# GpSimd forms own gates and keys head by head and sums the samples' states in a hybrid decoder layer

## Chip, cores and metric

The kernel runs on the 8 cores of one Trainium2 chip, the same program on each, every core with its own 64 rows of the prompt and its own window before them, four of them also with two samples each. The metric is device time in microseconds of the slowest core. Engines are called by their names or as the profile does: PE is TensorE, DVE is VectorE, ACT is ScalarE, POOL is GpSimd, SP is SyncE's DMA queue.

## The reference, cut

One decoder layer, for a prompt of 512 rows and for 8 samples of one row that carry a state:

```
f  = lb + (1 - lb) * sigmoid(xn @ w_f)           # forget gates, 8 heads of 128
kk = 1 - f;  qh = silu(xn @ w_q);  vh = xn @ w_v
S  = f * S + kk (outer) vh ;  o = qh @ S         # HGRN2, chunked over the prompt
xc = causal_conv(xn @ w_lx) ;  h = rglru(xc)     # second branch, a linear scan
out_a = (rmsnorm(o) * silu(xn @ w_og)) @ w_pa
out_b = (gelu(xn @ w_ly) * h) @ w_pb
x = x + rmsnorm((sigmoid(ga) * out_a + sigmoid(gb) * out_b) @ w_o)
x = x + rmsnorm((silu(gate) * up) @ w_fo)        # SwiGLU
```

For a sample the state is taken one step: new S[b, h] = f[b, h] * S[b, h] + kk[b, h] (outer) vh[b, h], with f and kk a column per key channel. It is an output, and the sample's o is read from it.

## The kernel before

All weights come as 77 **units** of 128 x 2048 float32 (1 MB), in the order in which TensorE needs them. A unit is split into a high and a low part so that three quick matmuls stand for one exact one: ScalarE copies it to the rounded `high` in two pieces of 1024 columns (`high`, L541), and `low` = unit - high is a subtraction on VectorE in the same two pieces (`make_low`, L337). TensorE starts unit u only when its low is counted full in `lo_ready` (`unit_in`). Places for high and low turn over every three units, so ScalarE's high(u + 3) waits until TensorE has used unit u (`used`).

Three stages matter here. In the **main stage** (units 4 to 11, two slots each, `main(i)`) TensorE forms the recurrence's inputs and the heads' forget gates for the whole window; VectorE's `forget_in(h)` scales a head's sums out of the bank, ScalarE's `forget(h)` takes the tanh, VectorE's `decays(h)` makes the decays of the 448 rows before the core's own. The last 64 columns (own rows) and the first two (samples) go into F apart. In the **row stage** (`U_Q` = 12 to 43: q at 12, og at 16 = `U_OG`, ly at 20 = `U_LY`, ga at 24 = `U_GA`, gb, pb, pa, w_o) the 66 own rows go through four units of each weight. The FFN follows from 44.

At own rows, the order of every engine is written by hand: a loop over units in which each unit's high, low or matmuls come first or last, and dictionaries `side` and `urgent` say what else stands at which unit. Within the row stage VectorE and TensorE also pass seven levels of a score back and forth: `score(i)` on TensorE after units 20 to 26, `scale(i)` and `take(i)` on VectorE (L1066 to L1085).

Around the change:

- `own_forget` (ScalarE, L619) takes the tanh of F for all heads at once after slot 17; `own_keys` (GpSimd, L444) then forms FO, KO, FS and kss (gates and keys of own rows and of samples) in six instructions and raises `own_ready`.
- GpSimd spreads the samples' value rows over all partitions by a DMA (L502) into VBC, `outer(p)` on ScalarE (L720) scales two heads of VBC by kss at units 17 to 20, and `sample_states(p)` on VectorE (L1095) forms S * f + VBC at units 18 to 21 in four instructions each.
- From unit 18 to 43 GpSimd takes the first 320 columns of each low (`pool_cols`, POOL_COLS). The low counts as full when both engines have done their part. Between its lows it zeroes QZ (L510) and issues DMAs (L515, L516).

Of the kernel before, what the change touches and what calls it, by code (L numbers as in the profile page):

```python
# [28 lines left out]
P = 128  # L29
# [7 lines left out]
NS = 2  # L37
# [37 lines left out]

OUTER0, SCORE0 = U_Q + 5, U_OG + 4
END_STATES = U_FFN + 7
# [50 lines left out]
def pool_cols(u):  # L128

    return POOL_COLS if U_Q + 6 <= u < U_FFN else 0  # L130

# [49 lines left out]
def decoder(nc, wts, w0_in, xt_in, xo_in, prm_in, gw_in, later_in, first_in, gains_in, ident_in, masks_in, shg_in,  # L181
            v_rows, y_out, hg_p, hg_s, tail_out):
    with ExitStack() as ctx:
# [256 lines left out]
        def _(eng):  # L440
            cp, tt = eng.tensor_copy, eng.tensor_tensor
            ch = Chain(eng, E("pool_order"))

            def own_keys():  # L444

                eng.wait_ge(E("f_own"), 1)
                A, c = lbp[:, 0:NH], lbp[:, NH:2 * NH]
                ch.link(tt(heads(FO), heads(FO), per_head(c, OWN), MUL))
                ch.then_wait(tt(FS, FS, per_head(c, NS), MUL))
                ch.link(tt(kss[:], per_head(c, NS), FS, SUB))  # L450
                ch.link(tt(heads(KO), per_head(c, OWN), heads(FO), SUB))
                tt(FS, FS, per_head(A, NS), ADD)
                tt(heads(FO), heads(FO), per_head(A, OWN), ADD).then_inc(E("own_ready"), 1)

# [28 lines left out]
            def carried(n):  # L483
# [5 lines left out]
                   xp[:, SEQ + CW - 1:NX].rearrange("p (b j) -> p b j", j=CW)[:, :, 1:CW]).then_inc(E("tail_ready"), 1)  # L489

            for k in range(KT):
                own_rows(k)
            eng.wait_ge(E("v_evac"), 8)
            eng.dma_start(v_rows, V[0:NS, 0, :]).then_inc(E("v_rows_out"), 16)
            for n in range(KT):
                carried(n)

            eng.wait_ge(E("v_rows_out"), 16)
            eng.wait_ge(E("tail_ready"), KT)
            eng.wait_ge(E("gates_done"), KT)  # L500
            eng.wait_ge(E("m1_ready"), KT)
            eng.dma_start(VBC, v_rows.partition_broadcast(P)).then_inc(E("vbc_in"), 16)  # L502
            own_keys()
            for u in range(U_Q + 2, U_FFN):
                low(u)
                if u == U_OG + 3:

                    used(eng, U_Q - 1)
                    eng.wait_ge(E("s0_evac"), 2)
                    eng.memset(QZ, 0.0).then_inc(E("qz_zeroed"), 1)  # L510
                if u == U_LY + 2:

                    eng.wait_ge(E("h_ready"), KT - 2)
                    eng.wait_ge(E("s0_done"), NH)
# [21 lines left out]
        def _(eng):  # L536
# [60 lines left out]
            def forget(h):  # L597
                eng.wait_ge(E("fp_ready"), h + 1)
                act(TH[:, 0:PRE], TH[:, 0:PRE], AF.Tanh, scale=0.5).then_inc(E("th_ready"), 1)

# [15 lines left out]
            def own_forget():  # L616
                for b in range(2):
                    eng.wait_ge(E(f"fp_free{b}"), NH // 2)
                act(F[:], F[:], AF.Tanh, scale=0.5).then_inc(E("f_own"), 1)  # L619

# [43 lines left out]
            def slot(i):  # L664
                if head(i - 3) is not None:
                    keys_turned(head(i - 3))
                if head(i - 4) == NH // 2 - 1:
                    start_states(0)
                if lru_pair(i - 4) is not None:
                    roots(lru_pair(i - 4))  # L670
                if lru_block(i - 3) is not None:
                    gates(lru_block(i - 3))
                if i == SLOTS - 1:
                    high(U_Q + 2)
                if lru_block(i - 1) is not None:
# [8 lines left out]
                if i == SLOTS + 1:  # L684
                    own_forget()

# [26 lines left out]
            def outer(p):  # L713

                if p == 0:
                    eng.wait_ge(E("vbc_in"), 16)
                    eng.wait_ge(E("own_ready"), 1)
                for h in (2 * p, 2 * p + 1):
# [114 lines left out]
            for p in range(NH // 2):  # L833
                side.setdefault(OUTER0 + p, []).append(lambda p=p: outer(p))
            for u in range(U_Q, U_FFN):
# [37 lines left out]
        def _(eng):  # L873
# [203 lines left out]
            def take(i):  # L1077

                if i == 0:
# [6 lines left out]
                                    banks[2 + i % 2][0:OWN, 0:SEQ // 2].rearrange(v, b=b)).then_inc(E("d_take"), 1)  # L1086

            def sample_states(p):
                if p == 0:
                    eng.wait_ge(E("ss_in"), 16)  # L1090
                    eng.wait_ge(E("own_ready"), 1)
                eng.wait_ge(E("outer_done"), p + 1)
# [187 lines left out]
        def _(eng):  # L1280
# [56 lines left out]
            def main(i):  # L1337
# [360 lines left out]
```

## Time and profile before

| what | us |
|---|---|
| median of the runs (388.75 to 388.9) | 388.83 |
| the profiled execution | 389.46 |
| its span, slowest core (core 5) | 387.7 |
| spans of the eight cores | 386.4 to 387.7 |

The profiled execution is 0.63 us above the median, and 1.8 us of it lie outside the span. All times of rows are microseconds from the span's start on core 5, where no other core is named. A row of the timeline tells start, length (of the whole row, where several instructions are merged), engine, line, operation, tiles and how often; in brackets stands how long the engine idled before it and what ended that.

### The profile page before, as it was taken

How to read it: one execution, taken by the hardware profiler on the slowest of the kernel's cores; microseconds unless marked ns; L12 is line 12 of the kernel's file. 1: busy time of each engine (PE TensorE's matmuls, PEld its weight loads, DVE VectorE, ACT ScalarE, POOL GpSimd, SP SyncE). 2: the span in 40 equal slices, each digit the busy share in tenths (PEclk: the TensorE clock that was granted, in tenths of full speed). 3: DMA queues.
4: the chain of work that ended last, by engine and by line, in shares of the span. 5: the costliest groups of instructions: out<-in, count | busy, mean ns of one | idle time of the engine just before them, and what ended most of it. 6: DMA issues, size and time to landing. Idle time of an engine off the chain costs nothing. (4 is left out here: it accounts for less than half of the span.)

```text
span 387.7 us, 5050 instructions; the slowest of 8 cores (386.4 to 387.7 us)
## 1 busy us (share of the span) xinstructions
PE 367.1 (95%) x1792; PEld 261.4 (67%) x1792; DVE 326.4 (84%) x504; ACT 265.5 (68%) x371; POOL 85.3 (22%) x106
## 2 busy tenths in 40 slices
PE   1999999999999999998989999999989999999993
PEld 1888878888888888865655658655555555565562
DVE  2897406699799699899999999999979999988983
ACT  4874441667472686379997996977777877778771
POOL 0008300101001001009648442377500000000010
PEclk9999999999999999999999999999979999999998
DMA  7997532202004920399999976999999999999840
GB/s 192 332 304 219 175 112 108 108 10 101 2 0 150 282 82 29 122 302 324 328 337 320 304 255 209 268 332 341 335 336 349 341 340 351 333 318 352 315 170 28
DMA packets 15075, 89.31 MB, mean 230 GB/s; under 512 B 2030, under 2 KB 2414, under 8 KB 4938
## 3 DMA queue, kind: packets, MB, share of 16 engines
q1 hardware_dynamic: 14266, 85.50, 66.0%
q0 software_dynamic: 784, 3.49, 3.0%
q8 instruction: 14, 0.23, 0.2%
q14 instruction: 11, 0.09, 0.1%
HBM read 87.08 MB, written 1.90 MB: 230 GB/s over the span
## 5 line engine op out<-in xcount | busy, mean ns | idle before, releaser
L337 DVE TENSOR_TENSOR wl<-raw,wh 128x1024 fp32r<-128x1024 f32 (+2 forms) x56 | 62.9, 1154 | 19.1 <-ACT wh L541 19.0
L541 ACT ACTIVATE wh<-raw 128x1024 fp32r<-128x1024 f32 (+1 forms) x56 | 53.1, 991 | 24.4 <-PE bank L1352 17.0
L1412 PE MATMUL bank<-wh,turned 128*66 128x512 f32 x168 | 54.6, 407 | 1.3 <-DVE turned L1189 0.8
L1352 PE MATMUL bank<-xgh,wh 128*128 128x512 f32 x96 | 39.3, 409 | 0.0
L1352 PE MATMUL bank<-xgh,wl 128*128 128x512 f32 x96 | 37.4, 390 | 0.0
L1352 PE MATMUL bank<-xgl,wh 128*128 128x512 f32 x96 | 37.4, 390 | 0.0
L1412 PEld LDWEIGHTS bank<-wh,turned 128*66 128x66 f32 x168 | 23.3, 142 | 17.5 <-issue 3.5
L1412 PE MATMUL bank<-wl,turned 128*66 128x512 f32 x84 | 33.9, 404 | 0.0
L1412 PE MATMUL bank<-whs,turned 128*66 128x512 f32 x104 | 32.6, 395 | 0.0
L337 DVE TENSOR_TENSOR wls<-raw,whs 128x1024 fp32r<-128x1024 f32 (+1 forms) x24 | 27.3, 1177 | 4.0 <-ACT whs L541 3.9
L541 ACT ACTIVATE whs<-raw 128x1024 fp32r<-128x1024 f32 x24 | 24.1, 1052 | 9.2 <-PE gix L1295 3.9
L487 POOL COPY tail<-conv_mem 128x3 f32<-128x3 f32 x8 | 4.5, 559 | 89.2 <-DVE conv_mem L994 74.1
L1412 PE MATMUL bank<-wh,xoh 128*66 128x512 f32 x52 | 21.3, 409 | 2.0 <-DVE wl L337 2.0
L337 DVE TENSOR_TENSOR wl<-late,wh 128x1024 fp32r<-128x1024 f32 (+1 forms) x18 | 21.4, 1227 | 0.5 <-ACT wh L541 0.5
L541 ACT ACTIVATE wh<-late 128x1024 fp32r<-128x1024 f32 x18 | 18.0, 1048 | 4.5 <-PE bank L1412 3.3
L1295 PE MATMUL bank<-wh,xgh 128*128 128x512 f32 x32 | 13.3, 417 | 8.2 <-DVE wl L337 8.2
L530 POOL DMA_DIRECT2D out_hg_s<-gw x1 | 0.6, 588 | 91.1 <-DMA raw<-in_wts 91.1
L1352 PEld LDWEIGHTS bank<-xgh,wl 128*128 128x128 f32 x96 | 18.0, 188 | 3.9
L1352 PEld LDWEIGHTS bank<-xgh,wh 128*128 128x128 f32 x96 | 18.0, 188 | 3.8 <-issue 0.2
L1352 PEld LDWEIGHTS bank<-xgl,wh 128*128 128x128 f32 x96 | 18.1, 188 | 3.8 <-issue 0.2
L1412 PEld LDWEIGHTS bank<-whs,turned 128*66 128x66 f32 x104 | 14.1, 137 | 9.5
L1412 PE MATMUL bank<-wh,xol 128*66 128x512 f32 x52 | 20.5, 394 | 0.0
(295 smaller groups left out, 960.1 us busy)
## 6 DMA issues: line engine op xcount, KB each, us to landing
raw<-in_wts SPq DMA_DIRECT2D x36, 1024.0 KB, 11.2
late<-in_wts SPq DMA_DIRECT2D x14, 1024.0 KB, 11.8
xt<-in_wts SPq DMA_DIRECT2D x13, 1024.0 KB, 12.4
V<-in_wts SPq DMA_DIRECT2D x7, 1024.0 KB, 13.6
vv<-in_wts SPq DMA_DIRECT2D x3, 1024.0 KB, 14.5
xt<-in_xt SPq DMA_DIRECT2D x8, 256.0 KB, 7.3
raw<-in_w SPq DMA_DIRECT2D x8, 256.0 KB, 7.4
spare<-in_wts SPq DMA_DIRECT2D x2, 1024.0 KB, 7.5
```

The source lines that it names most:

```text
L337: return eng.tensor_tensor(l[:, c0:c1], raw_unit(u)[:, c0:c1], h[:, c0:c1].bitcast(F32), SUB)
L487: cp(tail[:, n, 3:6], xp[:, SEQ:SEQ + CW - 1])
L530: eng.dma_start(hg_s, SS).then_inc(E("out"), 16)
L541: act(split_halves(u)[0][:, c0:c1], raw_unit(u)[:, c0:c1], AF.Copy).then_inc(E("hi_ready"), 1)
L1295: o = mm(banks[4 * hf + t], x[:, k, cols], w[:, kk * 512:(kk + 1) * 512], start=k == 0 and n == 0, stop=k == KT - 1 and n == 2)
L1352: o = mm(main_bank(i), w[:, cols], x[:, k], start=k == 0 and n == 0, stop=k == KT - 1 and n == 2)
L1412: o = mm(bank[0:M], x[:, k], w[:, kk * width:(kk + 1) * width], start=start and kk == 0 and n == 0, stop=stop and kk == 3 and n == 2)
```

## The change

Four parts. First, `forget_in` scales all 512 columns of a head into TH in one instruction, `forget` takes their tanh, and GpSimd's `own_keys(h)` forms the head's own and sample columns of FO, KO, FS, kss from TH in four instructions with per-partition scalars; the next `forget_in` waits for it, since TH is one buffer. `own_forget` goes, and the DMA that spreads the value rows is issued just ahead of head 7's `own_keys`. Second, the samples' states are summed on GpSimd, two heads at a time in two instructions of 512 columns. Third, `outer` stands at units 19, 21, 22 and 24. Fourth, GpSimd takes its 320 columns of the lows from unit 25 on only, after the states and the two DMAs.

```diff
-OUTER0, SCORE0 = U_Q + 5, U_OG + 4
+SCORE0 = U_OG + 4
+OUTER_AT = (U_OG + 3, U_OG + 5, U_OG + 6, U_LY + 4)
+LOWS_BY_POOL = U_GA + 1
...
-    return POOL_COLS if U_Q + 6 <= u < U_FFN else 0
+    return POOL_COLS if LOWS_BY_POOL <= u < U_FFN else 0
...
+            def own_keys(h):
+
+                eng.wait_ge(E("th_ready"), h + 1)
+                eng.wait_ge(E("c4_ready"), 1)
+                A, c, nc_ = (lbp[:, i * NH + h:i * NH + h + 1] for i in range(3))
+                eng.tensor_scalar(FO[:, h * OWN:(h + 1) * OWN], TH[:, PRE:SEQ], c, A, MUL, ADD)
+                eng.tensor_scalar(head_keys(h), TH[:, PRE:SEQ], nc_, c, MUL, ADD)
+                eng.tensor_scalar(FS[:, h], TH[:, 0:NS], c, A, MUL, ADD)
+                eng.tensor_scalar(kss[:, h], TH[:, 0:NS], nc_, c, MUL, ADD).then_inc(E("own_ready"), 1)
+
+            def sample_states(p):
+                if p == 0:
+                    eng.wait_ge(E("ss_in"), 16)
+                    eng.wait_ge(E("own_ready"), NH)
+                eng.wait_ge(E("outer_done"), p + 1)
+                pair = slice(2 * p, 2 * p + 2)
+                s = SS[:, :, pair]
+                f = FS[:, pair].rearrange("p h b -> p b h").unsqueeze(3).to_broadcast([P, NS, 2, P])
+                ch.then_wait(tt(s, s, f, MUL))
+                tt(s, s, VBC.rearrange("p b (h v) -> p b h v", h=NH)[:, :, pair], ADD).then_inc(E("ss_ready"), 1)
...
-            for n in range(KT):
-                carried(n)
...
-            own_keys()
-            for u in range(U_Q + 2, U_FFN):
+            for i in range(SLOTS):
+                if lru_block(i) is not None:
+                    carried(lru_block(i))
+                else:
+                    if i == SLOTS - 1:
+                        spread_values()
+                    own_keys(head(i))
+
+            used(eng, U_Q - 1)
+            eng.wait_ge(E("s0_evac"), 2)
+            eng.memset(QZ, 0.0).then_inc(E("qz_zeroed"), 1)
+            for p in range(NH // 2):
+                sample_states(p)
+            for u in range(U_GA, U_FFN):
                 low(u)
-                if u == U_OG + 3:
...
-                if u == U_LY + 2:
+                if u == U_GA:
 
                     eng.wait_ge(E("h_ready"), KT - 2)
                     eng.wait_ge(E("s0_done"), NH)
                     eng.dma_start(XO, xo_in).then_inc(E("xo_in"), 16)
...
             def forget(h):
                 eng.wait_ge(E("fp_ready"), h + 1)
-                act(TH[:, 0:PRE], TH[:, 0:PRE], AF.Tanh, scale=0.5).then_inc(E("th_ready"), 1)
+                act(TH, TH, AF.Tanh, scale=0.5).then_inc(E("th_ready"), 1)
...
-                act(F[:], F[:], AF.Tanh, scale=0.5).then_inc(E("f_own"), 1)
...
-                side.setdefault(OUTER0 + p, []).append(lambda p=p: outer(p))
+                side.setdefault(OUTER_AT[p], []).append(lambda p=p: outer(p))
...
-                tt(TH[:, 0:PRE], ps[:, 0:PRE], R[:, 0:PRE], MUL).then_inc(E("fp_ready"), 1)
-                tt(FO[:, h * OWN:(h + 1) * OWN], ps[:, PRE:SEQ], R[:, PRE:SEQ], MUL)
-                tt(FS[:, h], ps[:, 0:NS], R[:, 0:NS], MUL).then_inc(E(f"fp_free{h % 2}"), 1)
+                if h:
+                    eng.wait_ge(E("own_ready"), h)
+                tt(TH, ps, R[:], MUL).then_inc(E("fp_ready"), 1)
...
-                for h in (2 * p, 2 * p + 1):
-                    for b in range(NS):
-                        o = stt(SS[:, b, h], SS[:, b, h], FS[:, h, b:b + 1], VBC[:, b, cs(h)], MUL, ADD)
-                o.then_inc(E("ss_ready"), 1)
...
-                    eng.wait_ge(E(f"fp_free{i % 2}"), i // 4)
+                    eng.wait_ge(E("fp_ready"), 2 * (i // 4) - 1 + i % 2)
```

How the order moves, at three places. On GpSimd in the row stage before, from `own_keys` on (wl and wls are the lows; late, raw, V and xt are places where a unit waits):

```order
L453 TENSOR_TENSOR F<-F,lbp 128x512
L337 TENSOR_TENSOR wl<-late,wh 128x320 [waits hi_ready]
L337 TENSOR_TENSOR wls<-late,whs 128x320 [waits hi_ready]
L510 MEMSET late 128x1056 [waits s0_evac,unit_used]
L337 TENSOR_TENSOR wl<-raw,wh 128x320 [waits hi_ready] x2
L337 TENSOR_TENSOR wls<-raw,whs 128x320 [waits hi_ready]
L515 DMA vv<-in_xo 66x1024 [waits s0_done,h_ready]
L516 DMA V<-in_gains 66x1024
L337 TENSOR_TENSOR wl<-V,wh 128x320 [waits hi_ready]
L337 TENSOR_TENSOR wl<-xt,wh 128x320 [waits hi_ready]
L337 TENSOR_TENSOR wls<-late,whs 128x320 [waits hi_ready]
```

The last of these is unit 25. The same stretch of GpSimd now (gw holds the samples' states, conv_mem the scaled value rows):

```order
L454 TENSOR_SCALAR kss<-hgtmp,lbp 128x2
L525 MEMSET late 128x1056 [waits s0_evac,unit_used]
L464 TENSOR_TENSOR gw<-gw,F 128x2x256 [waits outer_done,own_ready,ss_in]
L465 TENSOR_TENSOR gw<-gw,conv_mem 128x2x256 [waits pool_order]
L464 TENSOR_TENSOR gw<-gw,F 128x2x256 [waits outer_done]
L465 TENSOR_TENSOR gw<-gw,conv_mem 128x2x256 [waits pool_order]
L464 TENSOR_TENSOR gw<-gw,F 128x2x256 [waits outer_done]
L465 TENSOR_TENSOR gw<-gw,conv_mem 128x2x256 [waits pool_order]
L464 TENSOR_TENSOR gw<-gw,F 128x2x256 [waits outer_done]
L465 TENSOR_TENSOR gw<-gw,conv_mem 128x2x256 [waits pool_order]
L534 DMA vv<-in_xo 66x1024 [waits s0_done,h_ready]
L339 TENSOR_TENSOR wls<-late,whs 128x320 [waits hi_ready]
```

Unit 25's 320 columns stand behind all four pairs of state sums and both DMAs; the seven lows ahead of it are gone.

On ScalarE at unit 24, before (wh is the high of unit 26, L701 the gelu of ly's second half, L647 to L652 the decay of the recurrence's block 6):

```order
L541 ACTIVATE wh<-late 128x1024 [waits unit_used,raw_in12]
L541 ACTIVATE wh<-late 128x1024
L701 ACTIVATE late<-bank,rr 66x512 [waits unit_used]
L647 ACT_TABLE_LOAD [waits act_order]
L647 ACTIVATE xt<-vv,c 128x514 [waits gate_evac]
L648 ACTIVATE vv<-vv,c 128x514
L652 ACTIVATE a<-xt 128x514 [waits act_order,v_ready]
L541 ACTIVATE wh<-raw 128x1024 [waits unit_used,raw_in0]
```

And now, at the same unit:

```order
L560 ACTIVATE wh<-late 128x1024 [waits unit_used,raw_in12]
L560 ACTIVATE wh<-late 128x1024
L713 ACTIVATE late<-bank,rr 66x512 [waits unit_used]
L661 ACT_TABLE_LOAD [waits act_order]
L661 ACTIVATE xt<-vv,c 128x514 [waits gate_evac]
L662 ACTIVATE vv<-vv,c 128x514
L666 ACTIVATE a<-xt 128x514 [waits act_order,v_ready]
L732 ACTIVATE conv_mem<-conv_mem,kss 128x128 x4
L560 ACTIVATE wh<-raw 128x1024 [waits unit_used,raw_in0]
```

The last `outer` (L732) comes behind high(26), the gelu and the decay, where its four instructions stood at unit 20 before.

On VectorE around units 20 to 23, before (L1095 are the samples' states, L1066 to L1085 the score's scales and takes):

```order
L337 TENSOR_TENSOR wl<-raw,wh 128x704
L337 TENSOR_TENSOR wl<-raw,wh 128x1024
L1095 SCALAR_TENSOR_TENSOR gw<-gw,F,conv_mem 128x128 x4
L337 TENSOR_TENSOR wls<-raw,whs 128x704
L337 TENSOR_TENSOR wls<-raw,whs 128x1024
L1095 SCALAR_TENSOR_TENSOR gw<-gw,F,conv_mem 128x128 x4
L1066 TENSOR_TENSOR late<-late,F 128x512
L1080 COPY_PREDICATED AT<-masks,bank 64x512
L337 TENSOR_TENSOR wl<-V,wh 128x704
L337 TENSOR_TENSOR wl<-V,wh 128x1024
L1095 SCALAR_TENSOR_TENSOR gw<-gw,F,conv_mem 128x128 x4
```

And now:

```order
L339 TENSOR_TENSOR wl<-raw,wh 128x1024 x4
L339 TENSOR_TENSOR wls<-raw,whs 128x1024 x2
L1078 TENSOR_TENSOR late<-late,F 128x512
L1092 COPY_PREDICATED AT<-masks,bank 64x512
L339 TENSOR_TENSOR wl<-V,wh 128x1024 x2
```

The states have left VectorE, and its lows of units 18 to 24 are whole, two pieces of 1024 columns each.

## Rows read from the trace of the kernel before

**Rows 1.** The page, part 1: TensorE's busy time and share of the span.

```profile
PE 367.1 (95%) x1792; PEld 261.4 (67%) x1792; DVE 326.4 (84%) x504; ACT 265.5 (68%) x371; POOL 85.3 (22%) x106
```

**Rows 2.** Waits of TensorE, its own line of lows: total us, times, longest.

```profile
PE bank L1412 <- DVE wl L337: 2.0, 2, 1.6
```

**Rows 3.** Timeline of TensorE: first matmuls of units 15, 23, 25, 29, 36, and scores.

```profile
177.18 0.44 PE L1412 MATMUL bank<-wh,xoh 128*66 128x512 f32 x1 [1.56 <-DVE wl L337]
...
200.91 1.12 PE L1442 MATMUL bank<-late,KO 128*64 128x32 f32 x16 [1.46 <-DVE late L1066]
...
205.51 1.12 PE L1442 MATMUL bank<-late,KO 128*64 128x32 f32 x16 [0.57 <-DVE KO L1075]
206.56 0.44 PE L1412 MATMUL bank<-wh,xoh 128*66 128x512 f32 x1
...
209.90 1.12 PE L1442 MATMUL bank<-late,KO 128*64 128x32 f32 x16 [0.37 <-DVE KO L1075]
...
214.93 0.44 PE L1412 MATMUL bank<-whs,xoh 128*66 128x512 f32 x1
...
229.58 0.44 PE L1412 MATMUL bank<-wh,xoh 128*66 128x512 f32 x1 [0.40 <-DVE wl L337]
...
257.64 0.65 PE L1412 MATMUL bank<-wh,turned 128*66 128x512 f32 x2 [0.54 <-DVE late L1146]
```

**Rows 4.** Timeline of VectorE: lows, a 512-column product out of a bank, head 7, states.

```profile
145.76 0.68 DVE L993 TENSOR_TENSOR conv_mem<-bank,R 128x512 f32<-128x512 f32 x1
...
160.69 2.36 DVE L337 TENSOR_TENSOR whs<-spare,wls 128x1024 fp32r<-128x1024 f32 x2
...
169.82 0.62 DVE L960 TENSOR_TENSOR hgtmp<-bank,R 128x448 f32<-128x448 f32 x1
...
170.56 0.68 DVE L1013 SCALAR_TENSOR_TENSOR xt<-xt,conv_mem 128x514 f32<-128x514 f32 x1
...
173.93 3.20 DVE L337 TENSOR_TENSOR wl<-raw,wh 128x1024 fp32r<-128x1024 f32 x2
...
191.21 1.84 DVE L1095 SCALAR_TENSOR_TENSOR gw<-gw,F,conv_mem 128x128 f32<-128x128 f32 x4
```

**Rows 5.** Timeline of GpSimd: own_keys, a DMA issue, lows of units 23 and 24.

```profile
176.01 1.19 POOL L449 TENSOR_TENSOR F<-F,lbp 128x16 f32<-128x16 f32 x1
...
181.46 2.02 POOL L453 TENSOR_TENSOR F<-F,lbp 128x512 f32<-128x512 f32 x1
...
196.18 0.60 POOL L515 DMA_DIRECT2D vv<-in_xo  x1
...
198.97 0.88 POOL L337 TENSOR_TENSOR wl<-V,wh 128x320 fp32r<-128x320 f32 x1 [1.66 <-ACT wh L541]
202.08 4.33 POOL L337 TENSOR_TENSOR wl<-xt,wh 128x320 fp32r<-128x320 f32 x1 [2.23 <-ACT wh L541]
```

**Rows 6.** Timeline of ScalarE: tanh of head 6, an outer, unit 24's work.

```profile
165.59 0.56 ACT L599 ACTIVATE hgtmp<-hgtmp 128x448 f32<-128x448 f32 x1
...
196.64 1.30 ACT L720 ACTIVATE conv_mem<-conv_mem,kss 128x128 f32<-128x128 f32 x4
...
209.63 2.01 ACT L541 ACTIVATE wh<-late 128x1024 fp32r<-128x1024 f32 x2 [2.58 <-PE bank L1412]
211.54 0.67 ACT L701 ACTIVATE late<-bank,rr 66x512 f32<-66x512 f32 x1
...
215.68 2.00 ACT L541 ACTIVATE wh<-raw 128x1024 fp32r<-128x1024 f32 x2
```

**Rows 7.** Windows, core 5: us, busy and count of PE, PEld, DVE, ACT, POOL; PEclk; DMA.

```profile
285.00:291.80 6.80, 6.00 (x18) 3.33 (x17) 5.41 (x9) 5.63 (x11) 0.00 (x0) 0.50 1.02 346
291.80:300.00 8.20, 8.20 (x39) 4.88 (x38) 7.29 (x9) 6.39 (x8) 0.00 (x0) 1.00 0.99 352
```

**Rows 8.** The same view on core 0, around its lower clock.

```profile
286.40:290.00 3.60, 3.30 (x8) 1.92 (x9) 3.11 (x5) 3.07 (x6) 0.00 (x0) 0.53 0.97 303
290.00:300.00 10.00, 10.00 (x46) 6.00 (x45) 9.03 (x12) 8.88 (x13) 0.00 (x0) 1.00 1.01 356
```

More of the change, by code:

```diff
@@ L442, in _ @@
             ch = Chain(eng, E("pool_order"))
[L444 to L453, printed above, removed]
+            def own_keys(h):
[16 more added lines that the diff above has]
+                tt(s, s, VBC.rearrange("p b (h v) -> p b h v", h=NH)[:, :, pair], ADD).then_inc(E("ss_ready"), 1)
             def low(u):
@@ L489, in carried, with spread_values @@
                    xp[:, SEQ + CW - 1:NX].rearrange("p (b j) -> p b j", j=CW)[:, :, 1:CW]).then_inc(E("tail_ready"), 1)
+            def spread_values():
+                eng.wait_ge(E("v_rows_out"), 16)
+                eng.wait_ge(E("tail_ready"), KT)
+                eng.wait_ge(E("gates_done"), KT)
+                eng.wait_ge(E("m1_ready"), KT)
+                eng.dma_start(VBC, v_rows.partition_broadcast(P)).then_inc(E("vbc_in"), 16)
             for k in range(KT):
@@ L494, in _ @@
             eng.dma_start(v_rows, V[0:NS, 0, :]).then_inc(E("v_rows_out"), 16)
-            for n in range(KT):
-                carried(n)
[L498 to L502, printed above, removed]
-            own_keys()
-            for u in range(U_Q + 2, U_FFN):
-                low(u)
-                if u == U_OG + 3:
-                    used(eng, U_Q - 1)
-                    eng.wait_ge(E("s0_evac"), 2)
-                    eng.memset(QZ, 0.0).then_inc(E("qz_zeroed"), 1)
-                if u == U_LY + 2:
+            for i in range(SLOTS):
[11 more added lines that the diff above has]
+            for u in range(U_GA, U_FFN):
+                low(u)
+                if u == U_GA:
                     eng.wait_ge(E("h_ready"), KT - 2)
@@ L614, in own_values @@
                 act(V[0:OWN, 3], V[OWN:P, 3], AF.Copy).then_inc(E("own_values"), 1)
-            def own_forget():
-                for b in range(2):
-                    eng.wait_ge(E(f"fp_free{b}"), NH // 2)
-                act(F[:], F[:], AF.Tanh, scale=0.5).then_inc(E("f_own"), 1)
             def sample_rows(n):
@@ L683, in slot @@
                     hidden(lru_block(i - 6))
-                if i == SLOTS + 1:
-                    own_forget()
             def silu_half(u0, hf, dst, signal):
@@ L716, in outer @@
                     eng.wait_ge(E("vbc_in"), 16)
-                    eng.wait_ge(E("own_ready"), 1)
+                    eng.wait_ge(E("own_ready"), NH)
                 for h in (2 * p, 2 * p + 1):
@@ L1064, in scale @@
                 if i == 1:
-                    eng.wait_ge(E("own_ready"), 1)
+                    eng.wait_ge(E("own_ready"), NH)
                     tt(QP, QP, FO, MUL).then_inc(E("d_level"), 1)
@@ L1086, in take @@
                                     banks[2 + i % 2][0:OWN, 0:SEQ // 2].rearrange(v, b=b)).then_inc(E("d_take"), 1)
[L1088 to L1092, printed above, removed]
-                for h in (2 * p, 2 * p + 1):
-                    for b in range(NS):
-                        o = stt(SS[:, b, h], SS[:, b, h], FS[:, h, b:b + 1], VBC[:, b, cs(h)], MUL, ADD)
-                o.then_inc(E("ss_ready"), 1)
             def gated_hidden():
@@ L1230, in _ @@
             urgent = {U_GB: [lambda: recurrences(KT // 2 - 1)]}
-            for p in range(NH // 2):
-                side.setdefault(OUTER0 + 1 + p, []).append(lambda p=p: sample_states(p))
             for i in range(LEVELS):
@@ L1432, in score @@
                 if i == 0:
-                    eng.wait_ge(E("own_ready"), 1)
+                    eng.wait_ge(E("own_ready"), NH)
                     eng.wait_ge(E("qp_ready"), 1)
@@ L1520, in _ @@
                 for hf in range(2):
-                    free = {0: (E(f"fp_free{hf}"), NH // 2), 1: (E("q_rows"), hf + 1), 2: (E("og_rows"), hf + 1),
+                    free = {0: (E("fp_ready"), NH - 1 + hf), 1: (E("q_rows"), hf + 1), 2: (E("og_rows"), hf + 1),
                             3: (E("ly_rows"), hf + 1), 4: (E("ga_rows"), hf + 1), 5: (E("gb_rows"), hf + 1),
```

## The prediction

> **What bounds the kernel now.** Read first the page's busy line, then TensorE's waits, then TensorE's timeline, because a change that moves work between helpers is worth only what TensorE waits for. TensorE is busy 95% of the span [rows 1]. In the main stage it records no wait at all, so instructions that leave VectorE there are worth nothing by themselves. In the stretch that the change touches, its waits are few: 1.56 us ahead of unit 15, for that unit's low, 1.46, 0.57 and 0.37 us ahead of the scores after units 21, 22 and 23, for VectorE's scales, and 0.40 and 0.54 us later, at units 29 and 36 [rows 3]; the list of waits holds the same 1.6 as its longest for a low [rows 2]. So the stage is near a balance: VectorE runs without a gap but is late by a few microseconds in all. The most that any relief of VectorE can give here is the sum of these waits, 4.9 us, 1.3% of the time. What can be lost is not bounded in that way, since TensorE waits for whoever brings a unit's low last, and from unit 25 on one of these is GpSimd.
>
> **The main stage.** Per head, three VectorE instructions become one of 512 columns. The three hold VectorE from 169.82 to 170.56, 0.74 us; a product of 512 columns out of a bank takes 0.68 [rows 4]. That is 0.1 us per head or less, under work that TensorE does not wait for. The new wait, `forget_in(h)` for `own_keys(h - 1)`, queues decays, convolution and lows behind it on VectorE. It is tightest at head 7: head 6's tanh ends at 166.15 [rows 6] and VectorE comes to head 7 at 169.82 [rows 4], so GpSimd has 3.7 us for four tiny instructions. The nearest rows are instructions of 16 columns at 1.19 us beside VectorE [rows 5], so 4.8 us at worst and a wait of 1.1 us; with the first two starting at once, none. I take none, and keep 1.1 for the range. `own_ready` itself is full sooner than at 183.5, where own_keys ended before [rows 5], and nothing is gained by it: `outer` and the scores come later anyway.
>
> Head 7's decays and the low of unit 15 end the wait at unit 15. That low takes 3.20 us, against 2.36 for such a pair alone [rows 4]: GpSimd's six own_keys instructions run beside it. They are gone from there, so 0.84 us comes back; the longer tanh (512 columns for 448) takes 0.1 of it. I take a lead of 0.7 us for TensorE at unit 15, with 0 and 0.84 as bounds.
>
> **Units 18 to 24.** VectorE loses 16 instructions of states (a four takes up to 1.84 us [rows 4]) and gains 7 x 320 columns of lows: 2.36 us for 2048 columns [rows 4] makes 0.37 us each, 2.6 in all. ScalarE's `outer` moves back, so it is not late either. With that the three waits for scales go: 1.46 + 0.57 + 0.37 = 2.4 us [rows 3]. It is bounded by 0 from below, since GpSimd's states now collide with VectorE's subtractions; I take 2.4. TensorE would then be ready for unit 25 at 214.93 - 0.7 - 2.4 = 211.8 [rows 3].
>
> **Unit 25, the new wait.** GpSimd's share of unit 25's low stands behind all state sums, and the last of these behind the last `outer`, which ScalarE now does at the end of its unit 24. Step by step. High(26) starts when TensorE has used unit 23, at 209.63 before [rows 6]; with the lead of 0.7 + 1.46 + 0.57 = 2.7 us by then, at 206.9. High(26), the gelu and the decay run up to 215.68, 6.05 us [rows 6], and the outer takes 1.30 [rows 6]: it is done at 206.9 + 7.35 = 214.25. This is already past 211.8. Then GpSimd does two instructions of 512 columns, two DMA issues and the 320 columns. No row shows a state sum on GpSimd. The nearest is a product of 512 columns with a broadcast operand, 2.02 us; from below, 320 columns at 0.88 make 1.41, from above, 320 columns at 4.33 make 6.9 [rows 5]. I take 2.02, the row of that size. The sum is 2 x 2.02 + 2 x 0.60 + 0.88 = 6.1 us [rows 5], since VectorE will be idle by the end, waiting for the score that follows unit 25. TensorE gets unit 25 at 220.4 instead of 214.93: 5.5 us later than before, after idling 8.6 us. With 1.41 it would be 4.3 us, with 6.9 it would be 15.
>
> Here the Trainium skill says, in "GPSIMD Engine Reference", section "Performance versus the Vector engine", that an addition of two tensors of 2048 columns takes 4497 ns on GpSimd and 2293 on VectorE, and that elementwise work belongs on VectorE. Scaled to 512 columns that would be 1.12 us, an estimate from that page, and the sum would be 1.8 us less; the rows are dearer, and they are taken. The rule speaks against this change, and the trace agrees that a column costs more there: 0.88 us for 320 columns is 2.8 ns each [rows 5], 2.36 for 2048 on VectorE 1.2 [rows 4].
>
> **The clock.** In the one stretch of the trace where TensorE starves between matrices, near 285 us, the granted clock falls to 0.50, the lower of its levels of 2.4 and 1.2 GHz, and stays there after work resumes. On core 5, 18 matmuls then take 6.00 us of busy time where 39 take 8.20 afterwards [rows 7]: 18 x 0.21 = 3.8, so 2.2 us are lost. On core 0, 8 take 3.30, against 46 in 10.00 [rows 8]: 1.6 us lost. An idle stretch of 8.6 us should bring the same. I add 2.0 us, with 0 and 2.2 as bounds.
>
> **After unit 25.** TensorE is late, so VectorE and ScalarE have caught up: the 0.40 at unit 29 and the 0.54 at unit 36 [rows 3] should go, 0.9 us. The cover is the stall itself; if VectorE falls back again by unit 36, half of it stays. GpSimd's other lows follow at once and are ready before TensorE, which is slow at first. The DMAs of xo and of the final gain leave GpSimd some 22 us later and are wanted only after w_o. On SP, the DMAs of units that take over places of unit 25 and later wait for their lows, so they start as much later as TensorE needs them later.
>
> **Sum.** +5.5 + 2.0 - 0.9 = +6.6 us against the profiled execution's 389.46 makes 396.1; that execution lies 0.63 above the median of 388.83, so the time predicted is 395.4 us, 1.7% slower than before. About 2%, 7.8 us or a time of 396.6, is what a measurement of this kernel can tell from no change.
>
> **Rivals.**
>
> 1. GpSimd is starved. Its 320 columns of unit 24 took 4.33 us while VectorE ran subtractions and scales back to back, where 0.88 did for unit 23 [rows 5]. If each of the last two state sums takes 4.33, unit 25 comes 4.6 us later still, at 400.0 us: slower than before by 2.9%. It decides from 2.6 us per sum on, where the time passes 396.6. For it: VectorE still has low 27 and a variance to do at that time. Against: it runs dry soon after, as TensorE gives it no score. The skill's same page, section "Specifications", has GpSimd share its ports into SBUF with VectorE, with contention where VectorE has two inputs from SBUF; the 4.33 against 0.88 agrees.
>
> 2. The clock does not fall, or is back at once: 395.4 - 2.0 = 393.4 us. For it: the fall near 285 came in a stretch with several waits in a row. Against: it is the only long thin stretch of the row stage, and it showed on cores 5 and 0 alike.
>
> 3. The cover holds: GpSimd's share of unit 25 is there by 211.8, because its chain is shorter than the rows say. Then TensorE keeps its lead of 3.1 and the 0.9: 389.46 - 0.63 - 4.0 = 384.8 us, faster than before, by 1.0%. For it: each part of the move does relieve VectorE. Against: the order alone, as ScalarE reaches the last outer 7.35 us after unit 23 is used, while TensorE needs only unit 24 and two scores, some 5.0 us by the old rows (unit 23 starts at 206.56, is used by 209.6, and unit 25 starts at 214.93, less the 0.37 waited [rows 3, 6]).
>
> **How the numbers follow.** The forecast has 0.50, rival 1 0.26, rival 2 0.15, rival 3 0.07, and 0.02 is left for something faster that I do not see. Around 395.4 the bounds of the sums (1.41, the lead, the clock) reach from 392 to 398, so a fifth of the forecast's own chance, 0.10, lies past 396.6. Slower by over 2% is 0.26 + 0.10 = 0.36, faster by over 2% 0.02, the rest, 0.62, within 2%. The range for 8 in 10 goes from 391.0 to 400.0: it leaves out rival 3 and the upper part of rival 1.
>
> **What would show it.** Right: TensorE waits some 8 us ahead of unit 25 with GpSimd's low as what ended it, and nothing ahead of the scores after units 21 to 23; the outer at unit 24 ends near 214; the two last state sums take about 2 us each; the granted clock is 0.5 for a few microseconds after 220; the low of unit 15 takes some 2.4 us. Wrong: if TensorE still waits for scales (then GpSimd's sums slow VectorE), if a `forget_in` waits for `own_keys`, if unit 25 starts before 217, or if the wait at unit 25 is short because TensorE comes to it late.

## The result and the profile after

The changed kernel takes 395.75 us, median of 11 runs (394.99 to 399.86), where the kernel before took 389.61 beside it: a ratio of 1.0188, 95% interval 1.0154 to 1.0222. The profiled execution took 394.99 us, its slowest core (core 5) 393.2. The spans say the same: the median core's span, taken for each execution and then over the executions, is 392.9 us against 387.25 for the kernel before beside e1 to e4, 5.7 us more. In 5 of 12 executions one or two cores end 3 to 5 us behind the others and set the time (398.3 to 399.9 us); why stays open, but e2 shows a like case. In some executions of the kernel before and of the experiments from e5 on, cores of one die or both run at a lower clock: the ratios leave these out, though the medians do not, and e9 to e11, all of whose executions had it, are compared by cores 4 to 7.

TensorE's waits after the change (the releasing engine and line, then total us, times, longest), on core 5, beside which [rows 2, 3] stand:

```profile
PE bank L1412 <- POOL wls L339: 6.8, 1, 6.8
PE bank L1442 <- DVE KO L1087: 1.4, 1, 1.4
...
PE bank L1412 <- DVE wl L339: 0.7, 1, 0.7
PE bank L1412 <- DVE late L1148: 0.5, 1, 0.5
PE bank L1366 <- DVE hgtmp L995: 0.5, 1, 0.5
```

One wait is new and long, for GpSimd's share of a low. On this core the three waits for scales have become one of 1.4, the wait at unit 29 is gone, the one at unit 36 (0.5) is not, and head 7's keys bring a new one of 0.5. TensorE's timeline, unit 15, the score after unit 24 and unit 25 [rows 3]:

```profile
177.07 0.44 PE L1412 MATMUL bank<-wh,xoh 128*66 128x512 f32 x1 [0.72 <-DVE wl L339]
...
212.69 1.12 PE L1442 MATMUL bank<-late,KO 128*64 128x32 f32 x16 [1.41 <-DVE KO L1087]
220.65 0.69 PE L1412 MATMUL bank<-whs,xoh 128*66 128x512 f32 x1 [6.85 <-POOL wls L339]
221.14 0.63 PE L1412 MATMUL bank<-whs,xol 128*66 128x512 f32 x1
...
224.13 0.50 PE L1412 MATMUL bank<-wls,xoh 128*66 128x512 f32 x1
224.47 0.40 PE L1412 MATMUL bank<-whs,xoh 128*66 128x512 f32 x1
224.70 0.39 PE L1412 MATMUL bank<-whs,xol 128*66 128x512 f32 x1
```

TensorE is done with the score at 212.69 + 1.12 = 213.81 and gets unit 25 at 220.65, 5.72 us later than before. The starts of the next nine matmuls lie 3.82 us apart in all; at the later pace of 0.23 they would take 2.1, so 1.7 us are lost. The windows of core 5 (us, busy and count of PE, PEld, DVE, ACT, POOL, then PEclk, DMA) show the lower of the two clock levels from the idle stretch on, until the ninth matmul of unit 25:

```profile
212.60:214.00 1.40, 1.12 (x16) 1.01 (x16) 1.40 (x4) 1.31 (x4) 0.00 (x0) 1.00 1.07 345
214.00:217.00 3.00, 0.00 (x0) 0.00 (x0) 3.00 (x4) 3.00 (x6) 2.14 (x2) 0.52 0.94 380
217.00:220.60 3.60, 0.00 (x0) 0.00 (x0) 3.60 (x5) 1.01 (x2) 3.59 (x5) 0.50 0.52 139
...
220.60:224.60 4.00, 3.95 (x10) 2.29 (x11) 2.03 (x4) 0.63 (x1) 2.11 (x2) 0.53 0.58 201
224.60:230.00 5.40, 5.40 (x45) 3.47 (x44) 3.58 (x6) 3.17 (x4) 1.02 (x1) 1.00 0.72 258
```

Where the fall begins differs by core. On core 0 the granted clock is already 0.59 from 213.25 to 213.60 us, while the score (212.40 to 213.59) still runs: there it falls ahead of the idle stretch, behind the score's wait of 1.42. On core 6 it is back at full when TensorE runs dry, and falls again at 216, within the idle stretch.

What GpSimd did: own_keys of head 7 (L451 to L454), two of its four pairs of sums (L464 product, L465 addition), a DMA issue and the low of unit 25 [rows 5]:

```profile
173.02 1.25 POOL L451 TENSOR_SCALAR F<-hgtmp,lbp 128x64 f32<-128x64 f32 x1
174.26 2.85 POOL L452 TENSOR_SCALAR KO<-hgtmp,lbp 128x64 f32<-128x64 f32 x1
177.10 3.41 POOL L453 TENSOR_SCALAR F<-hgtmp,lbp 128x2 f32<-128x2 f32 x1
180.49 3.42 POOL L454 TENSOR_SCALAR kss<-hgtmp,lbp 128x2 f32<-128x2 f32 x1
...
200.14 6.79 POOL L464 TENSOR_TENSOR gw<-gw,F 128x512 f32<-128x512 f32 x1 [3.38 <-ACT conv_mem L732]
207.01 1.81 POOL L465 TENSOR_TENSOR gw<-gw,conv_mem 128x512 f32<-128x512 f32 x1
...
214.78 1.04 POOL L464 TENSOR_TENSOR gw<-gw,F 128x512 f32<-128x512 f32 x1 [2.57 <-ACT conv_mem L732]
215.90 1.44 POOL L465 TENSOR_TENSOR gw<-gw,conv_mem 128x512 f32<-128x512 f32 x1
217.28 0.60 POOL L534 DMA_DIRECT2D vv<-in_xo  x1
...
218.41 2.19 POOL L339 TENSOR_TENSOR wls<-late,whs 128x320 fp32r<-128x320 f32 x1
```

The last pair starts when ScalarE's last outer ends, at 214.70; from there to unit 25 GpSimd works without a pause. ScalarE's rows [rows 6], high(26) and that outer:

```profile
207.39 2.01 ACT L560 ACTIVATE wh<-late 128x1024 fp32r<-128x1024 f32 x2 [0.36 <-PE bank L1412]
...
213.44 1.26 ACT L732 ACTIVATE conv_mem<-conv_mem,kss 128x128 f32<-128x128 f32 x4
```

VectorE's timeline [rows 4], forget_in of head 7, the low of unit 15, and at 206.47 the low of unit 25 with the scale behind it, while GpSimd works on the sums of the second and third pair:

```profile
170.46 0.69 DVE L974 TENSOR_TENSOR hgtmp<-bank,R 128x512 f32<-128x512 f32 x1 [0.32 <-POOL kss L454]
...
174.67 2.35 DVE L339 TENSOR_TENSOR wl<-raw,wh 128x1024 fp32r<-128x1024 f32 x2
...
206.47 3.44 DVE L339 TENSOR_TENSOR wls<-late,whs 128x704 fp32r<-128x704 f32 x2
209.83 1.26 DVE L1085 TENSOR_TENSOR late<-late,tot 128x256 f32<-128x256 f32 x1
211.01 1.28 DVE L1086 TENSOR_TENSOR tot<-tot 128x64 f32<-128x64 f32 x1
```

Two scale instructions take 1.26 and 1.28 us here. The third instruction of this scale, behind them, ends the score's wait of 1.41: GpSimd's sums are late themselves and, as e6 will show, make VectorE late too.

### The profile page after: what moved, and what is told of

Read it like the earlier page. It is cut to its first block, busy times and chain, and to the rows that moved or that the text cites. A ratio compares the mean times of both kernels' runs of the same rounds, so it can differ in the third digit from the quotient of the medians.

```text
span 393.2 us, 5058 instructions; the slowest of 8 cores (391.9 to 393.2 us)
## 1 busy us (share of the span) xinstructions
PE 367.8 (94%) x1792; PEld 261.8 (67%) x1792; DVE 323.8 (82%) x472; ACT 265.5 (68%) x370; POOL 106.1 (27%) x133
## 4 chain that ended last, share of the span: by engine, by line
PE 81%; DVE 6%; issue 5%; ACT 3%; POOL 2%; DMA 1%; DVEq 0%; SPq 0%; ACTq 0%; POOLq 0%
PE bank L1412 33%; PE bank L1352 19%; PE gra L1560 8%; PE bank L1295 6%; PE gra L1295 3%; PE gix L1295 3%; DVE wl L339 2%; PE bank L1442 1%; PE gix L1390 1%; PE gra L1390 1%; PE bank L1377 1%; DMA xt<-in_xt 1%; ACT wh L560 1%; PE gra L1467 1%; POOL wls L339 1%
## 5 line engine op out<-in xcount | busy, mean ns | idle before, releaser
L339 DVE TENSOR_TENSOR wl<-raw,wh 128x1024 fp32r<-128x1024 f32 (+2 forms) x56 | 62.0, 1138 | 18.5 <-ACT wh L560 18.3
L1412 PE MATMUL bank<-wh,turned 128*66 128x512 f32 x168 | 53.7, 402 | 1.4 <-DVE turned L1191 0.9
L339 DVE TENSOR_TENSOR wls<-raw,whs 128x1024 fp32r<-128x1024 f32 (+1 forms) x24 | 28.4, 1225 | 5.3 <-ACT whs L560 5.2
L451 POOL TENSOR_SCALAR F<-hgtmp,lbp 128x64 f32<-128x64 f32 x8 | 11.4, 1423 | 53.8 <-ACT hgtmp L618 53.7
L339 DVE TENSOR_TENSOR wl<-late,wh 128x1024 fp32r<-128x1024 f32 (+1 forms) x18 | 20.2, 1160 | 0.6 <-ACT wh L560 0.6
L1412 PE MATMUL bank<-wls,turned 128*66 128x512 f32 x52 | 20.4, 393 | 0.0
L1412 PE MATMUL bank<-wl,xoh 128*66 128x512 f32 x52 | 20.4, 393 | 0.0
```

The lines of the kernel that those rows point to most:

```text
L339: return eng.tensor_tensor(l[:, c0:c1], raw_unit(u)[:, c0:c1], h[:, c0:c1].bitcast(F32), SUB)
L451: eng.tensor_scalar(FO[:, h * OWN:(h + 1) * OWN], TH[:, PRE:SEQ], c, A, MUL, ADD)
L1412: o = mm(bank[0:M], x[:, k], w[:, kk * width:(kk + 1) * width], start=start and kk == 0 and n == 0, stop=stop and kk == 3 and n == 2)
```

## The experiments

Three questions: is it GpSimd's queue that sets unit 25, and which part of it; does the clock cost what was said; and why is so little left of VectorE's relief?

**e1, GpSimd's lows only from unit 28.** VectorE makes the lows of units 25 to 27 whole.

```diff
-LOWS_BY_POOL = U_GA + 1
+LOWS_BY_POOL = U_GA + 4
```

> GpSimd takes its columns of the lows from unit 28 instead of 25; all else as changed. Theory (TensorE starves at unit 25 for GpSimd's share, which stands behind the last state sums): the wait of 6.8 us at unit 25 and the fall of the clock behind it are gone, the waits for scores stay about as in the changed kernel (1.4), so TensorE starts unit 25 near 214 as before the change and the time is 387 to 390 us, ratio 0.995 to 1.002. Rival (the loss is that GpSimd's sums slow VectorE on their common ports): the sums are as they were and VectorE has 0.4 us more per low, so the time stays at 394 us or above, ratio over 1.01.

Measured: 391.13 us (389.85 to 391.73), above the 390 expected at most, ratio 1.0032 (1.0014 to 1.0049). The wait of 6.8 is gone, so unit 25 was late for GpSimd's share and for nothing else. Some 4.6 us return and not more, and the kernel is still 0.3% slower than the kernel before: two waits ahead of scores remain, 2.3 us together on its slowest core.

**e2, the last outer one unit sooner.**

```diff
-OUTER_AT = (U_OG + 3, U_OG + 5, U_OG + 6, U_LY + 4)
+OUTER_AT = (U_OG + 3, U_OG + 5, U_OG + 6, U_LY + 3)
```

> The last outer stands at unit 23, ahead of high(26), the gelu and the decay, so it ends about 6 us sooner. If ScalarE's late outer alone sets unit 25 (as the prediction had it), TensorE's wait of 6.8 falls to about 1 and the time to 388 to 390 us. If GpSimd is also behind (its sums of the second pair took 8.6 us in the changed kernel and the third ended only at 212.2), the last pair starts at 212.2 instead of 214.8 and only some 2.6 us of the wait go: 392 to 393.5 us, ratio 1.007 to 1.011.

Measured: 392.74 us (391.94 to 394.63), ratio 1.0088 (1.0060 to 1.0115). About half returns; TensorE still waits at unit 25, 0.4 us on core 6 and 1.8 on core 0. So the last outer holds GpSimd back, and once it is sooner GpSimd's own backlog does. Core 6 ends 2.7 us behind core 5 here, for other reasons: 1.4 of it stand at 288 us, where its first low had come 1.7 later, and the rest is a longer fall of the clock behind that.

**e4, the two DMA issues moved behind the low of unit 28.**

```diff
-                if u == U_GA:
+                if u == U_GA + 4:
```

> The two DMA issues of GpSimd stand behind its low of unit 28 instead of ahead of that of unit 25. Theory (every instruction of GpSimd between the last outer and that low is on the path): 1.1 us less, 394.5 us, ratio about 1.015. Rival (they lie beside the wait for a VectorE that holds the ports): no difference, 395.7.

Measured: 395.65 us (395.22 to 397.19), ratio 1.0154 (1.0123 to 1.0186); the median core span is 393.0 us against 392.9. Nothing came back. The low of unit 27 on VectorE and that of unit 25 on GpSimd, first in the changed kernel (core 5; GpSimd's row stands above), then in e4 (core 2):

```profile
217.87 2.01 DVE L339 TENSOR_TENSOR wl<-raw,wh 128x704 fp32r<-128x704 f32 x2
```

```profile
219.61 2.01 DVE L339 TENSOR_TENSOR wl<-raw,wh 128x704 fp32r<-128x704 f32 x2
219.04 3.30 POOL L339 TENSOR_TENSOR wls<-late,whs 128x320 fp32r<-128x320 f32 x1
```

GpSimd's low now starts 1.1 us sooner, right behind the sum, but takes 3.30 us instead of 2.19, and TensorE waits 6.84. In both kernels it ends 0.72 us after VectorE's low does (219.88 and 220.60; 221.62 and 222.34). So this starved low was not done sooner for being issued sooner; it ended behind VectorE's. On all eight cores of e4 and seven of the changed kernel it is the same; on core 6 of the changed kernel VectorE's low gave way instead (3.01 us) and GpSimd's took 1.48. The term of 1.2 us for the DMA issues was no term at all.

**e8, only the last pair of sums back on VectorE,** in the four instructions that stood there before the change.

```diff
-            for p in range(NH // 2):
+            for p in range(NH // 2 - 1):
                 sample_states(p)
...
+            for p in (NH // 2 - 1,):
+                side.setdefault(OUTER_AT[p] + 1, []).append(lambda p=p: sample_states(p))
```

> The changed kernel with the sums of the last two heads alone on VectorE, behind its low 27 and the variance at unit 25. Theory: GpSimd is then through with its sums at 212.2, issues the two DMAs by 213.4 and has its share of unit 25 by 214.3 to 215.6, where TensorE is ready at 213.8: the wait of 6.8 us shrinks to at most 1.8, and the time to 389.5 to 392 us. Rival: unit 25 was late for another reason (TensorE or ScalarE itself): 394 us or more, with the wait at unit 25 over 4 us.

Measured: 391.57 us, ratio 1.0047 (1.0032 to 1.0063). TensorE's wait for GpSimd, on the slowest core (core 0):

```profile
PE bank L1424 <- POOL wls L339: 1.1, 1, 1.1
```

So of the 6.8 us, nearly all stands behind the last pair: its outer, then its two instructions, then a low that meets VectorE.

**e3, 24 useless matmuls behind the score after unit 24.** They fill the idle stretch and write a bank that nobody reads.

```diff
+            def fill():
+                eng.wait_ge(E("gate_evac"), KT)
+                wide = xoh[:].rearrange("p k t -> p (k t)")[:, 0:512]
+                for k in range(24):
+                    mm(banks[6][0:M], xol[:, k % KT], wide, start=True, stop=True)
+            side[U_GA].append(fill)
```

> 24 matmuls of 512 columns without use (into a free bank, read by nobody) fill TensorE's wait ahead of unit 25, some 5.5 us of it; nothing else changes. Theory of the clock (the idling costs a stretch at the lower clock after it): the granted clock stays at 1.00 through 215 to 225, unit 25 takes 2.8 us instead of 4 to 5, and the time falls by 1.5 to 2 us to about 394 us, ratio about 1.013. Rival (the lower clock there costs nothing, as other engines set the pace behind unit 25): the time stays at 395.7, ratio 1.018.

Measured: 395.45 us (394.75 to 398.52), ratio 1.0157 (1.0111 to 1.0204), which settles nothing by itself, as one core decides each time. The median core span is 391.6 us against 392.9, 1.3 less. Windows of its slowest core (core 3):

```profile
210.00:213.60 3.60, 3.60 (x10) 1.91 (x10) 3.60 (x7) 3.50 (x5) 0.15 (x1) 0.53 1.06 373
213.60:220.00 6.40, 6.40 (x40) 4.04 (x39) 6.01 (x8) 4.35 (x8) 5.26 (x5) 1.00 0.36 125
220.00:226.00 6.00, 6.00 (x39) 3.75 (x37) 4.27 (x7) 2.58 (x4) 3.98 (x4) 1.00 0.94 234
```

Unit 25, at 221.00, now runs at the full clock. There is a fall on this core, but at 210, behind a wait of 1.64 us ahead of a score. On core 0 the fall comes behind a wait of 1.41 us, lies in the filler and is over by 217. The filler outlasts GpSimd's low, which is there at 220.05 on core 3 and 220.24 on core 0, where unit 25 starts at 221.00 and 220.49. So the idle stretch did cost clock behind unit 25, some 1.3 us net of what the filler holds back. A wait ahead of a score can be enough to start the fall; that it lasts past 220 is the idle stretch's doing.

**e6, e1 with the sums left out.**

```diff
-                ch.then_wait(tt(s, s, f, MUL))
-                tt(s, s, VBC.rearrange("p b (h v) -> p b h v", h=NH)[:, :, pair], ADD).then_inc(E("ss_ready"), 1)
+                cp(SS[:, 0, 2 * p, 0:1], SS[:, 0, 2 * p, 0:1]).then_inc(E("ss_ready"), 1)
```

> GpSimd's lows start at unit 28 as in e1, and the sums of the samples' states are left out (GpSimd copies one element per pair in their place), so the samples' states and what is read from them are not formed. Theory: what kept e1 at 391 us was that the sums and VectorE's two-input instructions slow each other; without them the waits of 1.6 to 2.0 and 0.75 us ahead of the scores and the fall of the clock behind them (some 7 slow matmuls, 1.5 us) go: 385 to 387.5 us, the scales take 0.41 us each again. Rival: VectorE is late because it makes the whole lows, without regard to the sums: the waits stay and the time is 389.5 to 391.5 us.

Measured: 387.35 us (387.26 to 388.87), ratio 0.9949 (0.9932 to 0.9966), 0.8% below e1. VectorE's low of unit 25 and the scale behind it, first in e1, then in e6, both on core 0:

```profile
206.47 3.76 DVE L339 TENSOR_TENSOR wls<-late,whs 128x1024 fp32r<-128x1024 f32 x2
210.15 1.26 DVE L1085 TENSOR_TENSOR late<-late,tot 128x256 f32<-128x256 f32 x1
211.33 1.29 DVE L1086 TENSOR_TENSOR tot<-tot 128x64 f32<-128x64 f32 x1
```

```profile
206.23 2.36 DVE L339 TENSOR_TENSOR wls<-late,whs 128x1024 fp32r<-128x1024 f32 x2
208.51 0.42 DVE L1081 TENSOR_TENSOR late<-late,tot 128x256 f32<-128x256 f32 x1
208.85 0.22 DVE L1082 TENSOR_TENSOR tot<-tot 128x64 f32<-128x64 f32 x1
```

The same rows, other durations. With the low of unit 22 in e1 and e6 (3.54 and 2.36) and the next scale (1.27 and 1.51 for 0.43 and 0.42), GpSimd's sums cost VectorE 1.18 + 1.40 + 0.84 + 1.07 + 0.84 + 1.09 = 6.4 us. Between 200 and 280 us e6 has no fall of the clock on any core, e1 has one on every core. One wait of 1.09 us is left ahead of a score, as VectorE's low of unit 27 waits for ScalarE.

**e7, e1 with all sums on VectorE.** As before the change, 16 instructions, four at the unit behind each outer; the first lines of the diff are GpSimd's, the last VectorE's.

```diff
-            for p in range(NH // 2):
-                sample_states(p)
...
+            for p in range(NH // 2):
+                side.setdefault(OUTER_AT[p] + 1, []).append(lambda p=p: sample_states(p))
```

> As e1 (GpSimd's lows from unit 28), but the sums are 16 instructions on VectorE again, four at a unit, behind the low of the unit after their outer (units 20, 22, 23, 25). VectorE gets some 6.4 us of work (1.84 + 1.73 + 1.75 + 1.12 for the four groups before the change) and loses the collisions (lows of 3.5 and 3.7 for 2.36 us, scales of 1.26 for 0.41). Theory: the two are about equal, as moving the sums to GpSimd gave VectorE next to nothing: 389.5 to 392.5 us. Rival: the relief by GpSimd is real, and VectorE is later by most of the 6.4 us: 394 us or more.

Measured: 390.05 us, ratio 1.0009 (0.9990 to 1.0027). Giving VectorE the work back costs nothing against e1 (1.0032). Two waits ahead of scores remain here too, 0.7 and 2.9 us on the slowest core, the longer one behind the last four sums. Four sums in VectorE's timeline, on the slowest core (core 6):

```profile
197.46 1.13 DVE L1105 SCALAR_TENSOR_TENSOR gw<-gw,F,conv_mem 128x128 f32<-128x128 f32 x4
```

Undisturbed a four takes 1.13 us, so the sixteen 4.5, less than the 6.4 that GpSimd's sums took from VectorE. Before the change a four took up to 1.84 [rows 4], while GpSimd made its share of a low.

**e5, the part of the main stage alone.** Sums on VectorE at units 18 to 21, GpSimd's lows from 18, as before.

```diff
-OUTER_AT = (U_OG + 3, U_OG + 5, U_OG + 6, U_LY + 4)
-LOWS_BY_POOL = U_GA + 1
+OUTER_AT = tuple(U_Q + 5 + p for p in range(4))
+LOWS_BY_POOL = U_Q + 6
...
```

> The part of the main stage alone: gates and keys head by head on GpSimd and the sooner spreading of the value rows; the sums are back on VectorE, outer at units 17 to 20, GpSimd's share of the lows from unit 18, as before the change. Theory: this part is worth the lead at unit 15 alone, which the changed kernel's trace shows as 1.0 + 0.85 between matmuls in place of 1.84 + 0.34, so 0.3 us: 388.3 to 389.8 us, a ratio of 0.996 to 1.001, and no wait of over 2 us ahead of unit 25. Rival: GpSimd's starved instructions (up to 3.4 us each for own_keys of head 7) delay what follows them, the first lows of the row stage: 391 us or more, with a wait on GpSimd at units 18 or 19.

Measured: 388.97 us, ratio 0.9982 (0.9972 to 0.9993): a gain of 0.7 us, small and sure, in place of 0.3. So the whole loss lies in the row stage. GpSimd's starved own_keys of head 7 hurt nobody: on core 2 they end at 183.6 us, and the first outer starts at 186.4.

**e9, e5 with GpSimd's lows from unit 28; e11, e5 with the last outer at unit 22 instead of 20; e10, both.** They are compared by the median span of cores 4 to 7, 387.8 us for the kernel before; these figures have no interval.

```diff
-LOWS_BY_POOL = U_Q + 6
+LOWS_BY_POOL = U_GA + 4
```

```diff
-OUTER_AT = tuple(U_Q + 5 + p for p in range(4))
+OUTER_AT = (U_Q + 5, U_Q + 6, U_Q + 7, U_LY + 2)
```

> As e5 (the main stage's part alone), with GpSimd's share of the lows from unit 28 instead of 18. Theory: a share of GpSimd beside VectorE gives VectorE little, since e5's trace has its 2 x 704 columns at 2.70 us beside GpSimd's share, where 2 x 1024 take 2.36 alone and 2 x 704 take 2.01 alone: 388.2 to 389.8 us, within 0.8 us of e5. Rival: the share is a relief of 0.35 us for each of ten lows, and the time is 391 us or more.

> As e5, with the last outer at unit 22 instead of 20 (ScalarE idles 2.3 us there, waiting for TensorE) and the last four sums on VectorE at unit 23 instead of 21. Theory: the wait of 1.43 us ahead of the score at unit 22 is made by these four instructions, 1.76 us ahead of the scale that it waits for; it goes, and a part of it (0.3 to 1.0 us) comes back at the score of unit 24: 387.6 to 388.9 us. Rival: it only moves: 389 to 390 us, with a wait over 1.2 us at unit 24.

> The edits of e9 and e11 together. Theory: their effects add, 387.4 to 389.4 us. Rival: without GpSimd's share VectorE has no room for the sums at unit 23, with a wait over 1.5 us ahead of the score at unit 24 or 25: 390 us or more.

Measured: 386.0 us for e9, 387.45 for e11, 385.6 for e10: 1.8, 0.35 and 2.2 less than before. e9 gains 1.1 us more than e5 does (0.7), more than was expected: GpSimd's share of these lows was not small relief but a burden. VectorE's pair of subtractions for unit 20's low, in e5 on core 2 (with GpSimd's share), then in e9 on core 5 (without):

```profile
188.78 2.71 DVE L339 TENSOR_TENSOR wl<-raw,wh 128x704 fp32r<-128x704 f32 x2 [0.64 <-ACT wh L560]
```

```profile
186.83 2.36 DVE L339 TENSOR_TENSOR wl<-raw,wh 128x1024 fp32r<-128x1024 f32 x2 [1.30 <-ACT wh L560]
```

VectorE takes longer for 1408 columns beside GpSimd than for 2048 alone. e11 fell: the wait moved (on core 5 1.0 us ahead of the score after unit 21 and 0.9 after unit 24), nearly as its rival has it. All three contain e5's part: over its 0.7, e9 gives 1.1 and e11 takes 0.35 away, but both together give 1.5, so the effects do not simply add, as theory had it; by these figures the later outer helps only where GpSimd makes no share of the lows. e10's rival, a wait of over 1.5 us, did not come, and TensorE's scores on core 5 have almost no wait:

```profile
202.46 1.12 PE L1454 MATMUL bank<-late,KO 128*64 128x32 f32 x16
206.43 1.12 PE L1454 MATMUL bank<-late,KO 128*64 128x32 f32 x16
210.69 1.12 PE L1454 MATMUL bank<-late,KO 128*64 128x32 f32 x16 [0.21 <-DVE KO L1087]
```

**e12, the kernel of e10 again.**

> The kernel of e10 once more, since one die ran at a lower clock in all runs of e9 to e11. On the other die the median core took 385.6 us in e10 where the kernel before took 387.8, so theory: 0.991 to 0.997 of the kernel before, faster than both kernels. Rival: the gain is lost where all eight cores run alike, as the slowest core decides: 0.998 or more.

Measured: of seven executions two count, 388.23 and 388.37 us, against 389.17 to 390.75 (six, median 389.64) for the kernel before beside it: 0.9965 by these two, inside what theory had, but without an interval. The slowest of cores 0 to 3 takes 384.1 to 386.6 us in all seven, and 386.8 to 388.4 in ten of eleven executions of the kernel before. In the profiled execution seven cores span 383.6 to 384.2 us, 3 less than before, and one 386.6, which had the longer fall of the clock near 285 that [rows 7] show. On some cores a part of the 3 us lies there: cores 0, 1 and 5 show no fall near 285, where all eight did before. So the version that keeps the main stage's part, leaves the sums on VectorE and gives GpSimd no lows before unit 28 is faster than both kernels by these executions, than the kernel before by 1.3 us.

## Why the prediction came out, step by step

- **The bound.** That TensorE's few waits, 4.9 us, are all that relief could give held: no kernel here gained more, 2.2 us even with the sums left out (e6).
- **Main stage, taken as nothing.** `forget_in(7)` waits 0.32 us (bound 1.1). Head 7's decayed keys come later by it, and TensorE waits 0.5 there. The low of unit 15 takes 2.35, as said, but not for the reason given: own_keys of head 7 stand beside it, and this time GpSimd gives way (3.41 us for two columns), so `own_ready` is full at 183.9, not sooner than before. That wait is 0.84 shorter; the net lead is 0.34 (0.11 by the rows, in an execution that is 0.22 us later at 165 us), not 0.7.
- **The three score waits, 2.4 us, said to go.** This step failed. They left, but one of 1.41 came at the score after unit 24 (on core 6 one of 1.59 at the score before it), so TensorE was ready for unit 25 at 213.81, not 211.8. The lower bound of the step, GpSimd's sums against VectorE's subtractions, was the likelier end: e1 against e6 show 6.4 us taken from VectorE. The prediction counted the relief of VectorE from the instruction list, named the collision as a bound and priced it on GpSimd's side alone.
- **ScalarE's chain.** High(26) at 207.39 (said 206.9), the last outer done at 214.70 (214.25). Held.
- **GpSimd's 6.1 us.** Measured 5.95 from the outer to unit 25, but by errors that cancel, so that this came out was luck: two sums 2.50 (said 4.04), the low 2.19 (said 0.88), and the DMA issues, 1.13, are not a term (e4). The low was priced for an idle VectorE; VectorE was at its low of unit 27 until 219.88. For a sum 1.04 and 1.44 were measured; the estimate of 1.12 us from the Trainium skill, "GPSIMD Engine Reference", section "Performance versus the Vector engine", was nearer than the row taken. The row of 2.02 was itself one beside VectorE's subtractions.
- **Unit 25.** 220.65 (said 220.4); the wait 6.85 (said 8.6).
- **The clock.** 1.7 us lost (said 2.0); e3 returns 1.3. Rival 2 fell. The idle stretch brings the fall on core 6, as said; on core 0 the score's wait had already begun it, and the idle stretch prolongs it.
- **Given back later, 0.9.** The 0.40 at unit 29 went, the 0.54 at unit 36 stayed, so 0.4.
- **Not foreseen.** In the profiled execution the fall near 285 is shorter on core 5 (8 slow matmuls for 14), 1.3 us to the good. Its length differs between cores and executions in all kernels here. The sum is then 5.72 + 1.7 - 0.4 - 1.3 = 5.7, and the span is 5.5 longer. The base was off too: the 0.63 taken off rests on two runs with a median of 388.83, and beside the changed kernel the kernel before took 389.61. The difference forecast is 6.6 us, the one measured 6.1.
- **Rivals.** Starvation is real (6.79 us for one product, 3.4 for two columns), but of the last two sums and VectorE's scale it was the scale that gave way (1.27 and 1.48 us for instructions that took 0.41 before); it was the low behind the sums that starved. The cover did not hold, as ScalarE's order alone had it.

## What to carry to other kernels

Before elementwise work goes from VectorE to GpSimd, price the collision on both engines: here 4.5 us of VectorE's work, once moved, cost VectorE 6.4 us in slower neighbours (e1 against e6), and the share of lows that looked like help was better taken back. Then look for the last thing in the new engine's queue that TensorE waits for, and follow it back through every in-order engine ahead of it (here ScalarE's last outer); the starved low of e4 ended no sooner for an earlier issue.

## What the hardware showed that was not expected

- GpSimd beside VectorE's back-to-back subtractions: a product of 512 columns takes 6.79 us where 1.04 does, and an instruction of two columns 3.41. The Trainium skill, "GPSIMD Engine Reference", section "Specifications", tells of contention with VectorE instructions that have two inputs in SBUF; the traces agree, and the price falls on both: VectorE's scale goes from 0.42 to 1.26 us, its pair of lows from 2.36 to 3.76.
- Which of the two gives way changes: the product of 200.14 gave way to six microseconds of VectorE's work, and then VectorE's low gave way to GpSimd's sums. In the changed kernel, e1, e2, e3 and e8 some cores had the long wait at one score and some at the next, in one execution; in e4 all eight had it at the same.
- The clock fell behind a single wait ahead of a score, of 1.8 us in e1 and of 1.41 in e3 (core 0), but not behind 1.46 in the kernel before [rows 3] nor behind 1.74 on core 6 of e1; the length of the wait alone does not tell. Where a fall meets slack it delays nothing: on core 6 of the changed kernel TensorE is slow from 209 to 212.7 and then waits 4.59 us for GpSimd's low instead of 6.85.
